# Keeping x in on-chip memory through the experts, with a weight ring of 19 slots

### What is the reference?

```python
x = x + sum_b(sigmoid(gate_b) * (y_b @ w_branch[b])) @ w_out
x = x + memory_cross_attention(rmsnorm(x), rmsnorm(mem))
h = rmsnorm(x)                                  # the router's and the experts' input
# top-1 of 4 groups, then top-2 of its 8 experts, for each of the 512 rows
for e in range(32):                             # w1, w3: 1024 x 512; w2: 512 x 1024
    ys[rows of e] = (silu(h[rows of e] @ w1[e]) * (h[rows of e] @ w3[e])) @ w2[e]
x = x + sum over the row's two experts of weight * ys
return rmsnorm(x) * final_norm
```

### What was edited?

x_sb keeps x from the cross attention to the end. The copy to x_scratch, its reload, and their semaphores are gone. The ring has the 18 slots and the one at the top, 19 in all; every load goes round this shorter ring. The positions and the order of the pieces stay.

```diff
@@ -126,7 +126,6 @@
 
 
         xn_dram = nc.dram_tensor("xn_scratch", [N, D], F32).ap()
-        x_dram = nc.dram_tensor("x_scratch", [N, D], F32).ap()
         ys_dram = nc.dram_tensor("ys_scratch", [SLOTS, D], F32).ap()
         list_dram = nc.dram_tensor("list_scratch", [EXPERTS * LIST, 1], I32).ap()
         jobs_dram = nc.dram_tensor("jobs_scratch", [1, P], I32).ap()
@@ -174,18 +173,14 @@
 
         PIECES, PW = 6, KD * FF // 2
         RING = 18
-        X_SLOTS = T * D // PW
-        DEPTH = RING + X_SLOTS + 1
+        DEPTH = RING + 1
         PLACES = [10, 11, 0, 1, 2, 3, 12, 13, 14, 15, 4, 5, 6, 7, 8, 9, 16, 17]
         ring_at, beyond = hT_at, hT_at + RING * PW * 4
         raw = [nc.alloc_sbuf_tensor_at(f"w_raw{j}", [P, PW], F32, offset=ring_at + PW * 4 * PLACES[j])
                for j in range(RING)]
-        raw += [nc.alloc_sbuf_tensor_at(f"w_raw{RING + j}", [P, PW], F32, offset=x_at + PW * 4 * j)
-                for j in range(X_SLOTS)]
         raw.append(nc.alloc_sbuf_tensor_at(f"w_raw{DEPTH - 1}", [P, PW], F32, offset=top - PW * 4))
         s_raw = [nc.alloc_semaphore(name=f"e_raw{j}") for j in range(DEPTH)]
         s_xs = [nc.alloc_semaphore(name=f"e_xs{b}") for b in range(2)]
-        s_parked = [nc.alloc_semaphore(name=f"x_parked{j}") for j in range(X_SLOTS)]
         w13v = [a[n].rearrange("l e (p k) f -> (l e) p (k f)", k=KD) for n in ("w1", "w3")]
         w2v = a["w2"].rearrange("l e (p k) d -> (l e) p (k d)", k=KF)
         W1A, W3A, W1B, W3B, W2A, W2B = range(PIECES)
@@ -1177,9 +1172,6 @@
                     wait_over(act, r_lg, t - 1)
                     nc.scalar.copy(h3T[t % 2][:, 0:4, :], pa[4][:].rearrange("p (k n) -> p k n", k=4)).then_inc(r_ea, 1)
 
-                def park(t):
-                    act.dma_start(x_dram[t * P:(t + 1) * P, :], x_sb[:, t, :]).then_inc(s_parked[t * X_SLOTS // T], 16)
-
                 for t in range(T):
                     act.wait_ge(e_x, 2 * t + 2)
                     wait_over(act, x2_ss, (T + t) * (t > 0))
@@ -1191,12 +1183,9 @@
                     nc.scalar.activation(sums3[:, t:t + 1], sums3[:, t:t + 1], ACT.Sqrt).then_inc(x2_sq, 1)
                     act.wait_ge(x2_xn, T + t + 1)
                     act.dma_start(xn_dram[t * P:(t + 1) * P, :], xn3[t % 2][:]).then_inc(s_xw[t % 2], 16)
-                    if t < T - 1:
-                        park(t)
                 h3_in(T - 1)
                 act.wait_ge(r_tb, T)
                 nc.scalar.copy(h3T[(T - 1) % 2][:, 4:8, :], pa[5][:].rearrange("p (k n) -> p k n", k=4)).then_inc(r_ea, 1)
-                park(T - 1)
                 act.wait_ge(r_gm, len(ROUTED))
                 for t in range(T):
                     nc.scalar.activation(squared[:, t * GROUPS:(t + 1) * GROUPS], lg[:, t, 0:GROUPS], ACT.Exp,
@@ -1777,9 +1766,7 @@
             f_ld = [[sem(f"f_ld{ch}{t}") for t in range(T)] for ch in range(2)]
             f_x, f_ss, f_ms, f_sq, f_o, f_done, f_gain, f_diag, f_last = (
                 sem("f_" + n) for n in ("x", "ss", "ms", "sq", "o", "done", "gain", "diag", "last"))
-            f_back = [sem(f"f_back{t}") for t in range(T)]
             LAST_IN = [p for p in ORDER if AT[p] >= AT[ORDER[-1]] + 1 - DEPTH]
-            OVER_X = [p for p in LAST_IN if RING <= SLOT[p] < RING + X_SLOTS]
             END = [p for p in LAST_IN if SLOT[p] < RING][:T + 1]
 
             def wait(eng, q, n):
@@ -1860,11 +1847,8 @@
                         load_piece(sp, q, n, loaded[q])
 
                 for j in range(RING, DEPTH):
-                    if j < RING + X_SLOTS:
-                        sp.wait_ge(s_parked[j - RING], 16 * T // X_SLOTS)
-                    else:
-                        sp.wait_ge(x2_xn, 2 * T)
-                        sp.wait_ge(r_ex, T)
+                    sp.wait_ge(x2_xn, 2 * T)
+                    sp.wait_ge(r_ex, T)
                     load_piece(sp, *ORDER[j], ORDER[j][0])
                 known = [piece for piece in FIRST_HALF[DEPTH:DEPTH + 8] if piece[0] < FIXED]
                 assert known == FIRST_HALF[DEPTH:DEPTH + len(known)]
@@ -1886,10 +1870,6 @@
                 ring(SECOND_HALF[:DEPTH - PIECES])
                 sp.wait_ge(o_xo, n + 1)
                 ring(SECOND_HALF[DEPTH - PIECES:])
-                for piece in OVER_X:
-                    freed(sp, *piece)
-                for t in range(T):
-                    sp.dma_start(x_sb[:, t, :], x_dram[t * P:(t + 1) * P, :]).then_inc(f_back[t], 16)
                 for piece in END:
                     freed(sp, *piece)
                 sp.dma_start(final_gain, bass.AP(a["rows"].tensor, 0, [[0, P], [1, D]])).then_inc(f_gain, 16)
@@ -2058,7 +2038,6 @@
                     pe.nop()
                 experts(JOB + 1, TURNS)
                 pe.wait_ge(s_hd, TURNS)
-                pe.wait_ge(f_back[T - 1], 16)
                 for half in range(2):
                     nc.tensor.matmul(ps_u[half], ident[:], x_sb[:, T - 1, half * FF:(half + 1) * FF],
                                      start=True, stop=False)
@@ -2232,7 +2211,6 @@
                                             ).then_inc(f_diag, 1)
 
                 def sums(t):
-                    dve.wait_ge(f_back[t], 16)
                     for ch in range(2):
                         dve.wait_ge(f_ld[ch][t], 16)
                         ins = nc.vector.scalar_tensor_tensor(x_sb[:, t, :], y_of(t, ch), wsel[:, ch, t:t + 1],
```

### What does the profiler show before the change?

How to read it: one execution, slowest core, us unless ns; L and a number is a source line. 1 busy time by engine, 2 the same in 40 slices (tenths; PEclk the granted TensorE clock), 3 DMA queues, 4 the chain that set the end, 5 groups by cost and what they waited for, 6 DMA issues and landing times.

```text
span 1332.8 us, 15428 instructions
## 1 busy us (share of the span) xinstructions
PE 1208.8 (91%) x6094; PEld 802.5 (60%) x6094; DVE 530.0 (40%) x953; ACT 405.8 (30%) x675; POOL 93.8 (7%) x124
## 2 busy tenths in 40 slices
PE   6999999999999999999999786999987898777783
PEld 5887877686678788888888665333333333333331
DVE  5324454566866538845435657111010010000014
ACT  5224443334542352234325332122121121111112
POOL 2000000000000000000000001122211111111100
PEclk9999999999999999999999997899999999999998
DMA  7222213211112322242432478999999999999996
GB/s 277 95 96 79 81 63 126 96 64 64 48 66 77 97 94 92 93 164 95 140 123 95 164 309 321 365 408 406 414 413 410 410 400 412 419 416 409 416 419 254
DMA packets 50588, 299.48 MB, mean 225 GB/s; under 512 B 8838, under 2 KB 9110, under 8 KB 21204
## 3 DMA queue, kind: packets, MB, share of 16 engines
q1 hardware_dynamic: 40896, 275.58, 53.0%
q0 software_dynamic: 8448, 18.71, 4.1%
q10 hardware_dynamic: 1172, 4.20, 0.8%
HBM read 292.33 MB, written 15.03 MB: 231 GB/s over the span
## 4 chain that ended last, share of the span: by engine, by line
PE 61%; SPq 22%; DVE 8%; DMA 6%; issue 2%; ACT 2%; DVEq 0%; POOLq 0%
SPq L203 20%; PE pz L567 14%; PE pz L583 12%; PE pz L599 6%; PE pz L1834 5%; PE pz L560 5%; DMA w_raw<-in_w 4%; PE pa L1844 3%; PE pa L856 2%; DVE s_lo L285 2%; PE pa L895 2%; PE pz L765 2%; PE pa L610 1%; SPq L1857 1%; DVE lru_tr L1434 1%
## 5 line engine op out<-in xcount | busy, mean ns | idle before, releaser
L1834 PE MATMUL pz<-w_raw,xT 128*64 128x512 f32 x1056 | 241.3, 604 | 47.2 <-DMA w_raw<-in_w 44.2
L1834 PEld LDWEIGHTS pz<-w_raw,xT 128*64 128x64 f32 x1056 | 80.3, 139 | 203.1 <-issue 199.5
L2198 DVE SCALAR_TENSOR_TENSOR tn<-tn,pz 64x512 f32<-64x512 f32 x33 | 22.4, 679 | 416.7 <-ACT tn L2089 416.7
L285 DVE TENSOR_TENSOR s_lo<-s_raw,s_hi 128x2048 fp32r<-128x2048 f32 (+1 forms) x68 | 138.5, 2037 | 56.4 <-ACT s_hi L280 55.7
L280 ACT CAST s_hi<-s_raw 128x2048 fp32r<-128x2048 f32 (+1 forms) x68 | 115.8, 1703 | 111.4 <-PE pz L599 41.1
L1844 PE MATMUL pa<-w_raw,hidT 128*64 128x512 f32 x528 | 120.6, 598 | 15.4 <-ACT hidT L2084 15.4
L567 PE MATMUL pz<-hT_hi,s_hi 128*128 128x512 f32 x288 | 116.6, 405 | 0.0
L567 PE MATMUL pz<-hT_hi,s_lo 128*128 128x512 f32 x288 | 113.0, 392 | 0.0
L567 PE MATMUL pz<-hT_lo,s_hi 128*128 128x512 f32 x288 | 112.9, 392 | 0.0
L2079 ACT COPY xT<-pa 128x512 f32<-128x512 f32 x33 | 19.3, 586 | 290.3 <-PE pa L1819 290.3
L583 PE MATMUL pz<-hT_hi,s_hi 128*128 128x512 f32 x256 | 102.2, 399 | 0.5
(11 more groups left out here) (372 smaller groups left out, 1872.5 us busy)
## 6 DMA issues: line engine op xcount, KB each, us to landing
w_raw<-in_w SPq DMA_DIRECT2D x192, 1024.0 KB, 28.0
s_raw<-in_w_mix SPq DMA_DIRECT2D x30, 1024.0 KB, 5.0
s_raw<-in_w_gb SPq DMA_DIRECT2D x32, 768.0 KB, 4.3
s_raw<-in_w_out_pieces SPq DMA_DIRECT2D x4, 1024.0 KB, 4.9
w_raw<-ys_scratch SPq DMA_DIRECT2D x8, 512.0 KB, 6.6
x_sb<-in_x SPq DMA_DIRECT2D x4, 512.0 KB, 4.9
rel_bias<-in_rel_tiles POOLq DMA_DIRECT2D x8, 256.0 KB, 3.1
decay<-in_decay POOLq DMA_DIRECT2D x8, 256.0 KB, 3.8
```

The source lines that it names most:

```text
L285: nc.vector.tensor_tensor(w_lo[n % 2][:, 0:w], w_raw[n % 2][:, 0:w], w_hi[n % 2][:, 0:w].bitcast(F32), ALU.subtract).then_inc(w_split, 1)
L1834: m = nc.tensor.matmul(ps_u[o][lo:lo + FIRST, :], xT[b][:, k * FIRST:(k + 1) * FIRST], raw[j][:, kk * FF:(kk + 1) * FF], start=k == 0, sto ...
```

### What were the times without the change?

| what | before |
|---|---|
| median of 3 runs (lowest to highest) | 1335.7 us (1333.29 to 1335.78) |
| the profiled execution's own time | 1334.37 us |
| its span | 1332.8 us |
| PE / PEld / DVE / ACT / POOL busy | 91% / 60% / 40% / 30% / 7% |
| DMA traffic in the whole span | 299.48 MB |
| loads of weight pieces (w_raw<-in_w) | 192, 1024 KB each, median 28.0 us from issue to landing |
| x to DRAM (x_scratch<-x_sb) | 4, 512 KB each, median 4.7 us to landing |
| x back (x_sb<-x_scratch) | 4, 512 KB each, median 23.1 us to landing |
| first gather of an expert's rows issued | 825.48 us |
| first up matmuls of the experts | 834.81 us |

### What did the forecast say?

The prediction took the transfer of the experts' weights to bound the kernel while they run. It summed 1335.7 + 5.1 (two pieces) - 2 (first gather) = 1338.8 us, with a range of 1333.5 to 1341.5 us.

### What happened to the run time?

About level: a run takes 0.29% more time than it did.

The changed kernel takes 1339.12 us (median of 9 runs, 1336.33 to 1340.78), the kernel before 1336.02 us in its 9 runs on the same chips. The ratio is 1.0029, with a 95% interval of 1.0019 to 1.004: slower by 3.9 us, between 2.5 and 5.3 us. The profiled execution of the changed kernel took 1339.12 us, and its span is 1337.0 us, against 1332.8 us.

A forecast was written before the change was run, and what follows sets the result against it.

The forecast's parts named there:

- The bound: While the experts run, the transfer of their weights at 411 GB/s limits the kernel, not TensorE.
- The price of the two pieces: At the experts' start, two lost slots move two pieces of weights into the stretch of full transfers: 5.1 us slower.
- The reload of x: Near the experts' end, it queues behind the last weights, so removing its 5.1 us of transfers gains nothing.
- The copy of x to DRAM: Before the experts start, removing it gains nothing: freed transfer time has nothing to fetch once the ring is full.
- The first gather: Ahead of the experts, with less preload sharing the engines, it takes 2 us less and starts them as much earlier.
- The sum: Over the whole kernel, 5.1 us for two pieces less 2 us for the gather, from 1335.7 to 1338.8 us.

### Why was the prediction right, and where one step missed?

The main cause of the slowdown is that two pieces of weights are no longer loaded before the experts start and have to be loaded in the stretch in which transfers never pause. With 21 slots of which only 19 were preloaded, and no copies, the kernel took 1338.26 us, 1.0028 times the time before; with all 21 preloaded and no copies it took 1332.85 us, 0.9994 times. Both leave out the last residual, and they differ only in when two slots are first filled and in the pace of the next eight loads.

- The bound, said to be the weights' transfers: right. From 900 to 1000 us DMA is fully busy at 411 GB/s before and after, and nearly all of the loss sits between the first up matmuls of the experts and the last that wait for weights: 457.83 us before, 461.58 us after, 461.29 us with 19 slots and both copies kept.
- The price of the two pieces, 5.1 us: right in size. The means over the traces are 457.0 us with 21 pieces preloaded and 462.0 us with 19, so 5.0 us. The profiled pair alone shows 3.75 us, because the changed kernel's first turn of up matmuls took 8.62 us and not 9.70: the granted clock was back to 0.71 in the stretch from 835 to 840 us, against 0.50. So its first freed slot was loaded again 5.21 us after the start of the experts, in place of 6.29 us, and from there to the last up matmuls that wait for weights it took 456.37 us against 451.54, 4.8 us more.
- The reload of x, said to stand behind the last weights and off the path: right. With 21 slots and no copies the time was 0.9994 of before (0.998 to 1.0007), and putting both copies beside a ring of 19 slots left it at 1.0028, against 1.0029 without them. The weights that the last waiting up matmuls need took 27.11 us from issue to landing before, with the reload issued at 1281.8 us while they were on their way, and 27.10 us after, with no reload behind them. The Trainium skill, DMA: Bandwidth & Descriptors, section Queues, rings and completion order, says that each DMA engine takes the descriptors of one queue in the order of the ring. The traces agree, with 0.01 us between the two.
- The copy of x to DRAM, said to be free: right within the same intervals. Together with the reload it can be worth at most the 2.7 us at which the interval of the kernel without copies ends. One trace points to a small price: with 19 slots and both copies kept the experts started 26.7 us after the last matmuls of the memory attention, against 24.5 to 25.1 us in the three other traces with 19 pieces preloaded. One trace does not settle it, and the median of that kernel is not longer (1.0028 against 1.0029).
- The first gather (of the first expert's rows), said to become 2 us faster with two pieces less ahead of it and so to start the experts 2 us earlier: this step missed. The experts started at 834.81 us before and at 834.82 us after. In the profiled execution the gather was faster (5.14 us against 7.47), but it was issued 2.34 us later, most of it because the granted clock of TensorE fell to 0.50 ahead of the router's last matmuls (3.65 us in place of 1.98). When the changed kernel was profiled again the clock held, the gather was issued on time, and it took 7.42 us: the preload of 19 pieces still kept DMA at shares of 1.01 and 0.94 in the stretches from 820 to 830 us. With 18 slots the queue was nearly empty by 825 us (a share of 0.16 in the next 5 us), the gather took 4.47 us, and the experts started 22.1 us after the last matmuls of the memory attention in place of 25.0. The gather's time goes with how much of the preload is still to come when it is issued, and a later issue lowers that as well as fewer pieces do. In the six traces with 18 or 19 pieces preloaded the preload ends before the gather lands: where 0.97 to 1.12 MB of weights were left at its issue (four traces) it took 4.30 to 5.14 us, where 1.86 and 2.06 MB were left it took 6.87 and 7.42 us. With 21 preloaded the weights moved beside it to its end, and it took 7.21 and 7.47 us. The Trainium skill, DMA: Bandwidth & Descriptors, section Issuing engines are not separate DMA queues, says that DMAs of different engines "ultimately run on the same 16 DMA engines and interleave with each other". The traces agree: this gather, issued by GpSimd, took 4.30 us beside 0.97 MB of the sync engine's preload and 7.47 us beside 2.75 MB.
- The sum, 5.1 - 2 = 3.1 us: near the measured 3.9 us (2.5 to 5.3), with one term at 0 in place of -2. That it came so near is in part luck: without that term the sum is 5.1 us, farther from 3.9 but inside the interval too. The 1.2 us between it and the middle are not settled; the copies (0.8 us by the middle of their own interval) may hold part of them.

### What carries over to other kernels?

Where a stage runs at the rate of its transfers until it ends, a buffer slot is worth the transfer that it lets you finish before the stage begins, 2.4 to 2.8 us for 1 MB here, and nothing that could be measured here once the stage runs: count the preloaded bytes, not the depth. Bytes that are saved count only if something waits for them or for what queues behind them; two copies of 2.1 MB here were worth 0.8 us at the middle of an interval that holds zero. And the last bytes of a preload can cost as much as they bring, if a small transfer that starts the stage has to share the engines with them: here the third piece was worth 2.4 to 2.8 us, and without it the gather was up to 3 us faster.

### What did the runs show that was not expected?

- One piece less in the preload was not slower: 18 slots took 1.0015 of the time before (1.0004 to 1.0025), 19 slots 1.0029. The stretch at the transfers' rate grew by 2.8 us, and the start of the experts came 2.8 us sooner than in the trace of 19 slots with the router at the full clock, for a gather of 4.47 to 4.84 us in place of 7.42 us. With 19 slots of which the last was loaded late the time was 1.0025 (1.0012 to 1.0037).
- Granted clock and gather trade places. In three of the four traces with 19 pieces preloaded the router's last matmuls ran at 1.2 GHz (3.65 us in place of 1.98 us), and the gather was issued 2.2 to 2.6 us later; in two of these three it took 5.14 us and 4.30 us, since the preload was nearly through, and the experts started when they would have anyway: 25.0 us and 24.5 us after the last matmuls of the memory attention, against 25.1 us at the full clock. In the third, where both copies were kept, it took 6.87 us, and the start came 26.7 us after.
- Within one kernel the executions spread by more than the effect: 1330.89 to 1338.38 us in 35 executions of the kernel before, where the granted clock over the span ranges from 0.986 to 0.978 at the two ends.
